# Sums of squares of the delta keys one piece later, second conformer pass and its normalisation some rows later, in the projection of a hybrid decoder layer

**Profiler page.** One profiled execution on the slowest core, in us unless ns is written; L12 is line 12 of the kernel. 1 busy time (PEld: TensorE's weight loads), 2 busy tenths in 40 slices (PEclk: granted clock), 3 DMA queues, 4 the chain that ended last, 5 costly groups with the idle time before them and its releaser, 6 DMA issues. The chain is left out here.

```text
span 1050.2 us, 16614 instructions; the slowest of 8 cores (1031.1 to 1050.2 us)
## 1 busy us (share of the span) xinstructions
PE 870.5 (83%) x6762; PEld 731.4 (70%) x6762; DVE 540.2 (51%) x1090; ACT 392.8 (37%) x611; POOL 236.5 (23%) x153
## 2 busy tenths in 40 slices
PE   2799999999599963658769889899683969999996
PEld 2677787878488853546547766677672769999996
DVE  3555056505727501558938849958442484443332
ACT  5455434344225420134234423434221464333322
POOL 4314020203014420122001131110011051444431
PEclk9999999999799985869879979899885879999998
DMA  7322221212123329955164362240403955554411
GB/s 218 124 81 68 81 81 61 81 60 80 61 86 110 97 84 166 188 148 107 58 113 100 71 130 67 53 83 17 76 25 95 336 210 218 185 181 181 182 61 41
DMA packets 104635, 117.15 MB, mean 112 GB/s; under 512 B 56560, under 2 KB 88176, under 8 KB 100080
## 3 DMA queue, kind: packets, MB, share of 16 engines
q1 hardware_dynamic: 101536, 103.64, 36.5%
q10 hardware_dynamic: 3024, 12.45, 3.1%
HBM read 95.14 MB, written 20.94 MB: 111 GB/s over the span
## 5 line engine op out<-in xcount | busy, mean ns | idle before, releaser
L72 PE MATMUL proj_acc<-layer_h_hi,proj_w_hi 128*128 128x512 f32 (+2 forms) x456 | 172.6, 379 | 1.2 <-POOL proj_w_lo L300 1.2
L73 PE MATMUL proj_acc<-layer_h_lo,proj_w_hi 128*128 128x512 f32 (+2 forms) x456 | 167.4, 367 | 0.0
L74 PE MATMUL proj_acc<-layer_h_hi,proj_w_lo 128*128 128x512 f32 (+2 forms) x456 | 167.3, 367 | 0.0
L300 POOL TENSOR_TENSOR proj_w_lo<-proj_w_raw,proj_w_hi 128x1024 fp32r<-128x1024 f32 x25 | 73.8, 2953 | 232.5 <-ACT proj_w_hi L318 232.4
L72 PE MATMUL out_bank<-out_h_hi,out_gu_hi 128*128 128x256 f32 x352 | 100.4, 285 | 3.7 <-POOL out_gu_lo L2172 3.7
L73 PE MATMUL out_bank<-out_h_lo,out_gu_hi 128*128 128x256 f32 x352 | 100.4, 285 | 0.0
L74 PE MATMUL out_bank<-out_h_hi,out_gu_lo 128*128 128x256 f32 x352 | 100.3, 285 | 0.0
L2167 POOL TENSOR_TENSOR out_w_lo<-out_w_raw,out_w_hi 128x1024 fp32r<-128x1024 f32 x22 | 73.9, 3361 | 110.9 <-ACT out_w_hi L2243 110.9
L72 PEld LDWEIGHTS proj_acc<-layer_h_hi,proj_w_hi 128*128 128x128 f32 x456 | 86.6, 190 | 16.3 <-POOL proj_w_lo L300 1.7
L73 PEld LDWEIGHTS proj_acc<-layer_h_lo,proj_w_hi 128*128 128x128 f32 x456 | 86.6, 190 | 14.8 <-issue 1.7
L74 PEld LDWEIGHTS proj_acc<-layer_h_hi,proj_w_lo 128*128 128x128 f32 x456 | 86.5, 190 | 13.8
(11 more groups left out here) (299 smaller groups left out, 1695.4 us busy)
## 6 DMA issues: line engine op xcount, KB each, us to landing
out_gu_raw<-in_w_gate_up SPq DMA_DIRECT2D x22, 1024.0 KB, 6.1
proj_w_raw<-in_w_in SPq DMA_DIRECT2D x26, 512.0 KB, 4.1
out_w_raw<-in_w_down SPq DMA_DIRECT2D x22, 512.0 KB, 3.6
turn_xt<-in_x SPq DMA_DIRECT2D x16, 512.0 KB, 6.6
proj<-proj_work ACTq DMA_DIRECT2D x6, 1024.0 KB, 3.9
form_kv<-proj SPq DMA_DIRECT2D x16, 384.0 KB, 5.1
form_bc<-rows SPq DMA_DIRECT2D x32, 192.0 KB, 5.2
proj<-proj_row ACTq DMA_DIRECT2D x4, 1024.0 KB, 4.0
```

The lines of the kernel that those rows point to most:

```text
L72: pe.matmul(out, w_hi, a_hi, start=start, stop=False)
L73: pe.matmul(out, w_hi, a_lo, start=False, stop=False)
L74: return pe.matmul(out, w_lo, a_hi, start=False, stop=stop)
L300: pool.tensor_tensor(w_lo[:, r % SPLIT, :], w_raw[:, r % RAW, :], w_hi[:, r % SPLIT, :].bitcast(F32), ALU.subtract).then_inc(lo_done, 1)
```

**Starting point.**

- median of 3 runs: 1055.06 us (1054.67 to 1084.3)
- the profiled execution, its time: 1052.19 us
- its span, from the first to the last instruction of the slowest core: 1050.2 us
- spans of the 8 cores: 1031.1 to 1050.2 us
- PE busy: 870.5 us (83% of the span)
- DVE, ACT, POOL busy: 540.2, 392.8, 236.5 us
- PE in the products of the projection: L72 172.6, L73 167.4, L74 167.3 us
- mean granted clock of the slowest core: 0.905

**Reference program.**

```
h = rms_norm(x, norm_w[0])
proj = h @ w_in                       # (2048, 1024) @ (1024, 3230)
(dn_qkv, dn_z, dn_b, dn_a, cf_u, n_q, n_kc, n_vc, n_ks, n_vs, n_kw, n_vw, n_gate) = split_cols(proj, IN_SPLITS)

# gated DeltaNet: short convolution (4 taps), silu, q and k divided by their norm per head of 64
qkv_c = silu(causal_depthwise_conv(dn_qkv, conv_w))
q = l2norm(heads(q)) * 64 ** -0.5     # t * rsqrt(sum(t * t) + EPS)
k = l2norm(heads(k))

# conformer convolution (256 channels, 31 taps)
val, gate = split(cf_u, 2)
c = causal_depthwise_conv(val * sigmoid(gate), dw_w) + dw_b
o_cf = silu(layer_norm(c, ln_w, ln_b))

mix = concat([o_dn, o_cf, o_nsa]) @ w_out
x = x + rms_norm(mix, norm_w[1])
f = (silu(h2 @ w_gate) * (h2 @ w_up)) @ w_down        # h2 = rms_norm(x, norm_w[2])
x = x + rms_norm(f, norm_w[3])
```

**Change tried.** In `project_in` alone, no work is added or taken away, and instructions move within the streams of three engines:

- PE: the sums of squares of the three keys. Before, the first two of their four sums are done behind piece 0 and the other two behind piece 1 of rows 4, 7 and 10. After, behind pieces 1 and 2. The queries' sums stay behind piece 2.
- DVE: the second conformer pass. Before in row 11, ahead of the convolution of DQ in row 12. After in row 13, behind the normalisation of DQ. The first pass stays in row 5.
- The conformer's layer norm: `cf_mean` and `cf_center` from row 15 to 16, `cf_squares` from 16 to 18, `cf_variance` from 17 to 19, `cf_root` and `cf_scale` from 18 to 20, `cf_out` from 19 to 21.

```diff
--- before.py
+++ after.py
@@ -454,7 +454,7 @@
                     act.activation(cf_sq[:, c, :], cf_conv[:, c, :], ACT.Silu, scale=ln_w[:, c:c + 1],
                                    bias=ln_b[:, c:c + 1]).then_inc(cf_done, 1)
 
-            between = {2: softplus, 5: decays, 16: cf_squares, 18: cf_root, 19: cf_out}
+            between = {2: softplus, 5: decays, 18: cf_squares, 20: cf_root, 21: cf_out}
             silus = [rows[r] for r in range(NR) for rows in (silu_row, root_row) if r in rows]
             act.preload_act_table_set("sqrt_and_others")
             act.wait_ge(zeroed, 2)
@@ -623,16 +623,18 @@
                     dve.wait_ge(h_hi_d, 2 * t + g + 1)
                     dve.tensor_tensor(h_lo[part(t, g)], turned[(2 * t + g) % TURNED][:, :].rearrange("p (k t) -> p k t", k=4),
                                       h_hi[part(t, g)].bitcast(F32), ALU.subtract).then_inc(h_lo_d, 1)
-            between = {1: small_by_token, 2: log_decay, 4: summed_decay, 6: decay_rows, 15: cf_center, 18: cf_scale}
+            between = {1: small_by_token, 2: log_decay, 4: summed_decay, 6: decay_rows, 16: cf_center, 20: cf_scale}
             dve.wait_ge(taps_in, 48)
             dve.wait_ge(zeroed, 3)
             for r, (tile, _) in enumerate(ROWS):
                 if r in between:
                     between[r]()
-                if tile < T_NQ and tile % 2:
-                    conformer(tile // 2)
+                if tile == T_CF + 1:
+                    conformer(0)
                 if r in root_row:
                     normalise(root_row[r])
+                if r == 13:
+                    conformer(1)
                 if tile in convolved:
                     convolve(tile)
 
@@ -720,7 +722,7 @@
                         product(r, c, k)
                         if k % 4 == 3 and c + 1 < TB:
                             turn(4 * c + 4 + 2 * r + k // 4)
-            between = {2: turn_small, 4: sum_decays, 5: turn_decays, 15: cf_mean, 17: cf_variance}
+            between = {2: turn_small, 4: sum_decays, 5: turn_decays, 16: cf_mean, 19: cf_variance}
             for r in range(EARLY, NR):
                 if r in between:
                     between[r]()
@@ -729,8 +731,8 @@
                     for k in range(KT):
                         product(r, c, k)
                     tile = root_row.get(r)
-                    if tile in LONG and c < 2:
-                        sum_squares(tile, slice(2 * c, 2 * c + 2))
+                    if tile in LONG and 1 <= c < 3:
+                        sum_squares(tile, slice(2 * c - 2, 2 * c))
                     elif tile in NORMED and tile not in LONG and c == 2:
                         sum_squares(tile, slice(0, 1))
```

**Estimate beforehand.** It took PE's waits for squares in the projection, with the slow clock behind them, as the bound. 20.9 + 0.9 - 2.2 - 5.4 - 1.3 = 12.9 us gained, giving 1042 us, range 1035 to 1050.

**Effect.** The kernel now needs 1.2% less time.

| | before | changed |
|---|---|---|
| median of the runs | 1055.06 us (3 runs) | 1043.16 us (4 runs) |
| ratio, 95% interval | | 0.988 [0.9838, 0.9922] |
| the profiled execution, span of its slowest core | 1050.2 us (core 2) | 1037.0 us (core 7) |
| mean of the spans of the 8 cores in it | 1041.3 us | 1024.1 us |
| projection's end, mean of the 8 cores | 382.8 us | 366.6 us |

A forecast was written before the change was run, and what follows sets the result against it.

The forecast's parts named there:

- part 1: Rows 4, 7, 10: key waits of 5.0 us and 1.7 us slow clock go; three emptying waits, 2.2 us, come.
- part 2: Row 13: second conformer pass behind the normalisation removes the first query's 11.7 us wait and 2.5 us of slow clock.
- The pass's length: Second conformer pass on VectorE, ahead of the second query's convolution: 16.4 us, bound 18.5, leaving PE 3.9 us slack.
- rival 2: Row 15: the second query inherits the wait, 8 us and 2.5 of slow clock, 1053 us; chance 0.08.
- The tail: Rows 21 to 25: ScalarE's output function waits for VectorE's scaling, so the projection ends 5.4 us later, lower bound 3.4.
- Two signs named ahead: ScalarE waits 5 us or more for VectorE's scaling; PE waits 4 to 7 us for GpSimd before rows 23 and 24.
- The slow clock behind the tail: Behind PE's idle time of some 6 us at the projection's end: 0 to 2.7 us lost, taken as 1.3.
- From the stage to the kernel: The next block starts behind the projection's end, so what the projection gains, 12.9 us, the kernel gains.
- 1 (no tail): Projection's end: the 5.4 us delay and 1.3 us of slow clock fall away, 1035.5 us; chance 0.12.
- 3: Slow clock behind every new wait, five places at 2.5 us, 12.5 instead of 1.3: 1053 us; chance 0.05.
- 4: Slower: DV+2's convolution waits for DV+1's store, holding ScalarE's output function in row 21; 1062 us at 20 us; chance 0.03.
- 5: Row 13: first query's squares stay late because ScalarE reaches them late; keys alone give 8 us or less, about 1050; chance 0.07.

The follow-up runs named there:

- the run with this part alone: The kernel before with only the keys' sums of squares moved behind pieces 1 and 2; ratio 0.9964 [0.9936, 0.9993].
- pass_only: The changed kernel with the keys' sums back behind pieces 0 and 1, pass and layer norm still moved; ratio 0.9904 [0.9864, 0.9944].
- pass_longer: The changed kernel with ten more tap instructions, 4.5 us in all, in the second conformer pass; one timed run, 1040.4 us.
- ln_early: The changed kernel with the six layer norm functions back at the rows of the kernel before, pass still in row 13; ratio 0.9957 [0.9925, 0.999].

**Why the prediction was right, and where it was not.**

The time, 1042 us, is 1.2 us from the measured 1043.2, and the likeliest case is the one that happened. Its steps, one by one:

- *The keys' waits* (part 1): 5.0 us gone and three waits for the emptying in front of rows 5, 8 and 11, as forecast. They are 0.44, 0.66 and 0.66 us, together 1.8 where the sum had 2.2. In front of row 5 two small transposes cover some of it. Shown by the run with this part alone.
- *The first query's wait* (part 2): 11.7 us gone, with its slow clock. Right. But the slack failed: it was to be 4.1 us and is 2.6 (squares ready at 265.02, PE asks at 267.58). The prediction let VectorE go on from the emptying; the store of the key came last, 1.5 us later. With the keys as before the slack is 4.2 us (pass_only: ready at 267.71, asked for at 271.86), so the keys' part takes 1.6 us of it, not 0.6.
- *The pass's length* failed: "the pass 16.4" and the bound "18.5" were both too short. It took 0.9 + 19.6 = 20.5 us. I had taken two passes for the two ends of the range without asking what made them differ. It was one subtraction of GpSimd's in the first and none in the second; where the pass now stands there are two. The slack of 3.9 us was 0.2 us. It cost nothing, by luck rather than by the working; rival 2 was much nearer than its 0.08.
- *The tail* failed in one term. "5.4 us later" was 3.6: the sum took DV+2's convolution at 13.18 us, as in before, and it ran at 11.13, the row of the lower bound (3.4 us). Before, GpSimd's subtractions began at 351.18, 355.42, 359.65 and 363.88 us, and the convolution ran from 351.51 to 364.69. Now they began at 330.25, 336.04 and 341.10, and it ran from 330.58 to 341.71. In both the last one began within its final 0.8 us and only got longer itself, so three lie in the old convolution and two in the new. Two signs named ahead were missed with it: ScalarE waited 3.23 us for VectorE and not 5 or more, PE 3.7 us for GpSimd and not 4 to 7.
- *The slow clock behind the tail*, "1.3 us", was taken as the middle of 0 and 2.7. It came on some cores and not on others: 1.5 us on five of eight, nothing on three, 0.9 us in the mean. The slowest core had none of it. The prediction read its rows on one core, where 1.95 us of wait cost 1.7 us and 1.94 us nothing; over all cores each of these two waits did both.
- *Sum*: 20.9 + 0.9 - 1.8 - 3.6 - 0.9 = 15.5 us by the same terms with their measured sizes. The stage became 15.7 to 15.9 us shorter in the mean of the cores, its end came 15.5 to 16.2 us earlier. The forecast for it, 12.9, was 3 us short, mostly by the tail.
- *From the stage to the kernel* the prediction assumed that all of it arrives. In the mean of the eight spans 17.2 us arrived in the first trace of the changed kernel and 14.9 in the second, which fits, but the mixing block's mean alone moves by more than that from trace to trace. The slowest core gained 13.2 us in its span, for it had the longest mixing block of the eight, 426.2 us, against 422.1 on the slowest core of before. That block wasn't changed and its mean differs by 0.8 us, so this is its scatter. That the kernel's 11.9 us lie so near 12.9 is therefore in part two misses that cancel. What makes the mixing block differ by up to 27 us between cores stays open.
- *Rivals*: 1 (no tail) did not happen, though it takes only the output function's place to get the hold back. 2 did not happen, by 0.2 us. 3 happened in part: no slow clock behind the waits of 0.44 to 0.92 us, but behind the one of 2.2 us on five of eight cores. The Trainium skill, TensorE: Matmul & The Clock Gate, section "HAM oscillation", tells of a loop that restarts at the slow clock after each wait. These traces agree behind the waits of 4.2, 11.7 and 13.2 us on every core, behind 1.94 and 2.2 us on some, and not behind the shorter ones. 4: DV+2's convolution never waited for a store, but its mechanism did appear, at DV's, with 1.5 us that the slack covered. 5 did not happen: the first query's squares were ready 2.6 us before PE asked.

**What to carry to other kernels.**

When an engine's order is written by hand, a long piece of work belongs behind the last operation that somebody waits for and ahead of the next, and everything that consumes its result has to move with it: without that the wait only changes its name (11.7 us became 13.2). When a duration is taken from two rows that differ, find the cause of the difference before calling them a range, since the new place may have more of that cause than either. And when a block behind the change scatters more than the change is worth, read the change at the end of its own stage on all cores. The same goes for the clock: one core's trace showed none of a slow stretch that five of eight cores had.

**What the runs showed of the hardware.**

VectorE and GpSimd hold each other up. A tap of 256 elements (two tensors from SBUF) takes 0.485 us alone and about 2.5 us when a subtraction of GpSimd's on 1024 elements falls into it, which is as long as that subtraction. Four taps and two subtractions of the changed kernel:

```profile
275.14 6.08 DVE L513 SCALAR_TENSOR_TENSOR proj_cf_conv<-proj_cf_val,proj_taps_cf,proj_cf_conv 128x256 f32<-128x256 f32 x4
275.89 5.05 POOL L300 TENSOR_TENSOR proj_w_lo<-proj_w_raw,proj_w_hi 128x1024 fp32r<-128x1024 f32 x2 [18.64 <-ACT proj_w_hi L318]
```

Four taps alone would be 2.1 us with their gaps. The same 2.0 us per subtraction is in the passes (15.59, 17.6, 19.62 us with none, one and two inside) and in the large convolutions (9.14, 11.15 and 13.2 us with one, two and three). Not counted is a subtraction that begins while the convolution's last operation runs and ends behind it. It costs the convolution nothing and gets longer itself (in the changed kernel 2.84 us at 341.10 and 4.47 us at 310.0, against some 2.4 us alone). This fits the Trainium skill's GPSIMD Engine Reference, section "Specifications", by which GpSimd shares its SBUF interfaces with VectorE and contends with its instructions that have two SBUF inputs.

TensorE's granted clock in the 5 us behind a wait, on all eight cores of the traces: 1.00 behind every wait of 0.44 to 1.15 us. Behind the second and third key waits of the kernel before, 1.94 us long, 0.66 in eight of 16 cases and 1.00 in the others. Behind 2.2 us in the changed kernel, 0.66 on five of eight cores (four in its second trace) and 1.00 on the others. Behind 4.2 us (pass_longer) 0.50 to 0.74, behind 11.7 us (before) 0.50 to 0.53, behind 13.2 us (ln_early) 0.50 to 0.72, on every core. The slow stretch behind 2.2 us costs 1.5 us. What decides which cores get it is not shown.
